# Norms by halves of the tokens, and attention blocks that begin with their scores, in a two-layer hybrid diffusion step

## The chip, the cores and the metric

One core of one Trainium2 chip runs the whole program. The metric is the device time of one execution in microseconds (us). Columns are tokens, partitions are features.

## The reference

One inference step of a backbone of two layers, for 128 context and 512 latent tokens of width 1024. Context and latent tokens have modulation vectors of their own.

```python
def rms_norm(x, g=None):
    y = x * rsqrt(mean(x * x, axis=-1) + NORM_EPS)
    return y if g is None else y * g

def layer(x, cond, p, ctx):
    mod = silu(cond) @ p['w_mod'] + p['b_mod']
    shift1, scale1, gate1, shift2, scale2, gate2 = split(mod, 6)
    h = rms_norm(x, p['norm1_g']) * (1 + scale1) + shift1
    out, ctx_out = mixer(h, p, ctx)
    x = x + gate1 * out
    h2 = rms_norm(x, p['norm2_g']) * (1 + scale2) + shift2
    return x + gate2 * (square(relu(h2 @ p['w_ff1'])) @ p['w_ff2']), ctx_out
```

`mixer` projects h once, feeds Fourier mixing, attention of 8 heads (64 plain and 32 rotary features each; context tokens read context alone, latent tokens read all 640) and gated linear attention from it, and projects the gated sum of the three. After both layers there is one last norm.

## The kernel before

All tokens lie along the free dimension: 640 columns, in two halves of 320 (`HALF`), of which the first holds the 128 context tokens and 192 latent ones. The residual stream `x` is 8 parts of 128 features. Five engines run queues written out by hand, held together by semaphores.

A large product is a *tile* of weights: 512 KB, 8 steps of 128x128. SP streams the tiles into four raw buffers (`RAW`), each load behind the release of the buffer's former tile: a main tile is released by VectorE's split (`w_ready`), a modulation tile by its matmuls (`mod_mm`). ScalarE rounds a tile to its upper part (`split_hi`, L975), VectorE makes the rest (`split_lo`, L1257); there are two split slots, and `split_next(i)` splits tile i + 2 behind tile i. TensorE then makes 8 steps of 3 matmuls (upper by upper, rest by upper, upper by rest) for each half: 48 matmuls of 320 columns (`k_step`, L528) into a pair of PSUM banks. `mm_done` counts finished tiles, `pair_free` the pairs that VectorE has read.

A layer has 116 tiles: 12 of the input projection, 8 of gates (`gates`, L630), 24 of the mixers' projections, 8 of the output (from `OUT0`), 64 of the MLP (from `FF0`), the last 8 of which are added to `x`. The modulation's weights (`mod_pair`, L577: two tiles of eight matmuls of 512 columns, read from the raw buffers) are strewn between them; `modulation(i)` runs those that are due behind tile i.

The norm inside a layer, after the output projection, and the one between the layers, after the MLP, run alike. VectorE adds each finished tile to `x` (`add_to_x`, L1324, three instructions of 128, 192 and 320 columns), ScalarE squares it (`square`, L991), VectorE sums the squares (`add_square`, L1297). Then `bubble` takes the place of further products: TensorE runs a first modulation pair, the mean square (`mean_square`, L598 and L601, eight matmuls with a table of ones) and a second pair. ScalarE takes Ln and Exp (`rsqrt`, L995 and L996, with a load of Exp's table), VectorE scales each part (`norm`, L1309), ScalarE applies scale and shift (L1009) and rounds (L1012), VectorE makes the rest (L1257). `two_products` runs the first two tiles behind the norm, the second by `LAG` = 2 steps behind the first, so that they use each part as it comes.

The attention stage of a layer has 4 pairs of heads by 5 blocks of 128 queries, block 0 being the context. The turn of the finished probabilities of head n is `turn_probs(n)` on TensorE (L639) and `probs_turned(n)` on ScalarE, a copy from PSUM into `pT`. `scores(u)` (L775, L780) makes both heads' scores of a block, VectorE finds the maximum (L1425), ScalarE the exponential and its sum (L1106), VectorE divides (L1429, L1431). `values(u)` (L805) multiplies turned probabilities by values. `query_key_part` makes queries and keys of the next pair of heads, in fifths, under the blocks of the current one (the last pair has none to make). TensorE's order:

```python
for u in range(BLOCKS + 1):
    if u >= 1:
        turn_probs(2 * u - 2)
    if u < BLOCKS:
        scores(u)
    if u >= 1:
        turn_probs(2 * u - 1)
    if u < BLOCKS and u // 5 + 1 < HEADS // 2:
        query_key_part(u // 5 + 1, u % 5)
    if u >= 1:
        values(u - 1)
```

The final norm is scaled by VectorE (L1617), eight parts of 640 columns, each written out by SP.

## Time and profile of the kernel before

| | |
|---|---|
| median of 3 executions | 2179.58 us (2178.24 to 2182.72) |
| the profiled execution | 2178.92 us, of which the span is 2177.1 us |
| TensorE matmuls | 2059.4 us busy, 95% of the span, 14480 instructions |
| VectorE | 952.0 us, 44%, 1669 instructions |
| ScalarE | 752.2 us, 35%, 1362 instructions |
| chain of work that ended last | TensorE 87%, VectorE 7%, ScalarE 3% |

The span runs from the first instruction to the last of the profiled execution; what lies around it makes up the rest of its time. A timeline gives for each group of neighbouring instructions its start, its length, engine, line, what it writes and reads, shapes and count, and in brackets the idle time ahead of it and what ended it. "PEclk" is the share of full speed that TensorE's clock was granted.

### The profile page before, as it was taken

To read this page: it belongs to the slowest core of one execution; us is meant where nothing else is said; L and a number is where in the kernel's file an instruction comes from. 1 tells how busy PE (TensorE), PEld (TensorE's weight loads), DVE (VectorE), ACT (ScalarE), POOL (GpSimd) and SP (SyncE) were. 2 spreads that over 40 slices of the span, in tenths; PEclk is the share of its full clock that TensorE was granted. 3 is DMA by queue.
4 is the path that set the end of the run, shared out by engine and by line. 5 is a ranking of instruction groups with operands and counts; after the bars stand their busy time and mean duration, and the time that the engine had idled before them with its cause. 6 is when DMAs were issued, how large, how long until landed. Compare 5 with 4: busy or idle time off the path is not lost.

```text
span 2177.1 us, 33394 instructions
## 1 busy us (share of the span) xinstructions
PE 2059.4 (95%) x14480; PEld 1886.4 (87%) x14480; DVE 952.0 (44%) x1669; ACT 752.2 (35%) x1362; POOL 22.6 (1%) x45
## 2 busy tenths in 40 slices
PE   5999889999989999999989998999999899999997
PEld 3985578889979999999989755888999799999996
DVE  3245576333453343333443455952344533333334
ACT  4535444222353131322354355442232522222232
POOL 0000000000000000000000000000000000000000
PEclk9999999999999999999999999999999899999998
DMA  8210002453223233333342100115422222222221
GB/s 348 70 49 11 1 25 88 163 188 125 73 84 114 78 107 116 106 100 105 118 136 70 40 1 1 45 56 202 158 80 73 84 79 77 78 68 79 78 78 49
DMA packets 52002, 195.88 MB, mean 90 GB/s; under 512 B 6032, under 2 KB 6096, under 8 KB 51088
## 3 DMA queue, kind: packets, MB, share of 16 engines
q1 hardware_dynamic: 48384, 174.61, 24.0%
q0 software_dynamic: 3472, 19.14, 2.3%
q8 instruction: 115, 1.88, 0.4%
q14 instruction: 31, 0.25, 0.0%
HBM read 187.79 MB, written 5.93 MB: 89 GB/s over the span
## 4 chain that ended last, share of the span: by engine, by line
PE 87%; DVE 7%; ACT 3%; issue 1%; DMA 1%; SPq 0%; ACTq 0%; DVEq 0%
PE ps L528 69%; PE ps L630 3%; PE ps L639 3%; PE ps L775 2%; PE ps L577 2%; PE ps L752 1%; PE ps L780 1%; PE ps L805 1%; DVE w_lo_parts L1257 1%; DVE scratch L1530 1%; DMA scratch<-in_first 1%; DMA w_raw<-in_stream 1%; PE ps L699 1%; ACT scratch L1106 1%; DVE scratch L1431 1%
## 5 line engine op out<-in xcount | busy, mean ns | idle before, releaser
L528 PE MATMUL ps<-h_hi_parts,w_hi_parts 128*128 128x320 f32 x2176 | 507.4, 315 | 17.9 <-DVE h_lo_parts L1257 11.6
L528 PE MATMUL ps<-h_lo_parts,w_hi_parts 128*128 128x320 f32 x2176 | 499.1, 311 | 0.0
L528 PE MATMUL ps<-h_hi_parts,w_lo_parts 128*128 128x320 f32 x2176 | 498.7, 311 | 0.0
L975 ACT CAST w_hi_parts<-w_raw 128x512 fp32r<-128x512 f32 x464 | 263.7, 617 | 497.4 <-PE ps L528 497.4
L1257 DVE TENSOR_TENSOR w_lo_parts<-w_raw,w_hi_parts 128x512 fp32r<-128x512 f32 x464 | 299.0, 686 | 309.9 <-ACT w_hi_parts L975 309.3
L528 PEld LDWEIGHTS ps<-h_hi_parts,w_hi_parts 128*128 128x128 f32 x2176 | 364.8, 189 | 48.4 <-DVE h_lo_parts L1257 21.5
L528 PEld LDWEIGHTS ps<-h_lo_parts,w_hi_parts 128*128 128x128 f32 x2176 | 367.4, 190 | 0.0
L528 PEld LDWEIGHTS ps<-h_hi_parts,w_lo_parts 128*128 128x128 f32 x2176 | 366.8, 189 | 0.0
L528 PE MATMUL ps<-hid_hi_parts,w_hi_parts 128*128 128x320 f32 x1280 | 293.0, 310 | 3.3 <-DVE merged L1572 3.3
L528 PE MATMUL ps<-hid_lo_parts,w_hi_parts 128*128 128x320 f32 x1280 | 291.7, 309 | 0.0
L528 PE MATMUL ps<-hid_hi_parts,w_lo_parts 128*128 128x320 f32 x1280 | 291.6, 309 | 0.0
L1324 DVE SCALAR_TENSOR_TENSOR x<-ps,modulation,x 128x128 f32<-128x128 f32 (+2 forms) x240 | 90.9, 434 | 347.8 <-PE ps L528 330.8
L528 PEld LDWEIGHTS ps<-hid_hi_parts,w_hi_parts 128*128 128x128 f32 x1280 | 213.5, 188 | 13.0 <-issue 9.2
L528 PEld LDWEIGHTS ps<-hid_hi_parts,w_lo_parts 128*128 128x128 f32 x1280 | 214.1, 188 | 0.0
L528 PEld LDWEIGHTS ps<-hid_lo_parts,w_hi_parts 128*128 128x128 f32 x1280 | 213.9, 188 | 0.0
L1599 DVE TENSOR_TENSOR gla_r<-gla_q_k 128x640 f32<-128x640 f32 x64 | 52.8, 825 | 236.9 <-ACT gla_q_k L1228 236.8
L1228 ACT ACTIVATE gla_q_k<-ps 128x640 f32<-128x640 f32 x64 | 45.1, 705 | 252.2 <-PE ps L528 252.2
L630 PE MATMUL ps<-h_hi_parts,w_hi_parts 128*128 128x320 f32 x256 | 83.2, 325 | 0.0
L1425 DVE TENSOR_REDUCE softmax_stats<-ps 128x1 f32<-128x640 f32 (+1 forms) x80 | 53.7, 713 | 61.5 <-PE ps L780 61.3
L639 PEld LDWEIGHTS ps<-tables,scratch 128*128 128x128 f32 x372 | 40.4, 141 | 46.1 <-DVE scratch L1431 27.6
L630 PE MATMUL ps<-h_lo_parts,w_hi_parts 128*128 128x320 f32 x256 | 79.3, 310 | 0.0
L1200 ACT ACTIVATE low_rank_latents<-ps 128x640 f32<-128x640 f32 x32 | 22.5, 703 | 164.2 <-PE ps L528 164.2
(219 smaller groups left out, 1846.0 us busy)
## 6 DMA issues: line engine op xcount, KB each, us to landing
w_raw<-in_stream SPq DMA_DIRECT2D x312, 512.0 KB, 3.6
scratch<-in_first SPq DMA_DIRECT2D x10, 512.0 KB, 14.2
small_weights<-in_small POOLq DMA_DIRECT2D x2, 2048.0 KB, 10.3
h_scratch<-in_first SPq DMA_DIRECT2D x6, 512.0 KB, 17.0
x<-in_xT POOLq DMA_DIRECT2D x2, 1280.0 KB, 11.1
x<-in_xT POOLq DMA_DIRECT2D x8, 320.0 KB, 4.6
x_kept<-x POOLq DMA_DIRECT2D x8, 320.0 KB, 2.5
x<-x_kept POOLq DMA_DIRECT2D x8, 320.0 KB, 4.5
```

Of the source, the lines that this page charges most:

```text
L528: ins = mm(pair(o)[:, h, :], w[:, s % 2, k, :], a[:, k, h * HALF:(h + 1) * HALF], start=(first and n == 0), stop=(last and n == 2))
L577: last = mm(ps[cols:cols + 32, unit_bank(u), :], cs[:, 2 * j + i, :], tiles[i][:, 4 * P * c:4 * P * (c + 1)], start=(j == 0), stop=(j == U ...
L630: last = mm(ps[:, 7 - h, 0:HALF], w[:, s % 2, k, :], a[:, k, h * HALF:(h + 1) * HALF], start=(k == 0 and j == 0), stop=(k == KT - 1 and j ...
L639: return nc.tensor.transpose(out, src, tab(C_ID))
L775: mm(ps[:, 2 * a + j, 0:up - lo], qn[rows, b, i * P:(i + 1) * P], kn[rows, b, lo:up], start=True, stop=False)
L975: copy(wh[:, s % SPLIT, ks, :], raw[:, t % RAW, ks, :]).then_inc(w_hi, 1)
L1200: fn(halves(G[:, 1 + q, :]), pair(o + q), ACT.Sigmoid).then_inc(pair_free[(o + q) % 2], 1)
L1228: fn(halves(gqk[:, q % 2, :]), pair(q), ACT.Relu).then_inc(pair_free[q % 2], 1)
L1257: return tt(dst, full, hi.bitcast(F32), ALU.subtract)
L1324: ins = stt(x[:, k, cols], src, modv[:, gate * KT + k, g:g + 1], x[:, k, cols], ALU.mult, ALU.add)
L1425: v.tensor_reduce(stat[:, 0, n % 4:n % 4 + 1], src, AX.XY, ALU.max, negate=True).then_inc(negmax, 1)
L1599: tt(hid[:, q % 2, :], gqk[:, q % 2, :], gqk[:, q % 2, :], ALU.mult).then_inc(hid_sq, 1)
```

## The change

Norms by halves. The last two tiles ahead of a norm (`last_two`) run all matmuls of half 1, tile by tile, then all of half 0; the two tiles behind it (`first_two`) do the same, half 0 with a lag of 4 steps in place of 2. A mean square covers one half: that of half 1 stands behind step 3 of the first of the two tiles in half 0, that of half 0 behind step 4 of the tiles behind the norm. Additions, squares, the sum of squares, factor and scaling are done by halves. Modulation pairs due at these tiles run behind their half 0. VectorE scales and multiplies by the factor in one instruction, ScalarE adds the shift and rounds in one, VectorE makes the rest in one; the half with context columns takes two instructions of each, for its two sets of vectors. In VectorE's loop over half 1 stand the splits of two weight tiles, the sum of the other half's squares and the last addition; in ScalarE's stand the last square and a split. The first norm of the program keeps its mean square whole and is scaled by halves, its odd parts on VectorE. The final norm is scaled and written out by halves. The stream of weights keeps its order.

Attention. The context block comes last of five (`query_block`). TensorE begins a block with its scores; then it turns the first head of the block before, multiplies values two blocks behind (`pT` has a second buffer in parts of `x`, which aren't in use there), makes queries and keys, and turns the second head. ScalarE follows that order.

The diff, cut: SP first, then TensorE, ScalarE and VectorE. The semaphores and the first norm are left out.

```diff
--- before.py
+++ after.py
+HALVES = (1, 0)
...
+def query_block(u):
+
+    return (u + 1) % 5
...
-        pT = M[:, 6:8, :]
+        pT = (M[:, 6:8, :], x[:, 5:7, :])
...
-            for k in range(KT):
-                sp.wait_ge(fin_y, k + 1)
-                sp.dma_start(yT[:, k, :], M[:, k, :]).then_inc(y_out, 16)
-            sp.wait_ge(y_out, 16 * KT)
+            for n in range(2 * KT):
+                k, cols = n % KT, half_cols(HALVES[n // KT])
+                sp.wait_ge(fin_y, n + 1)
+                sp.dma_start(yT[:, k, cols], M[:, k, cols]).then_inc(y_out, 16)
+            sp.wait_ge(y_out, 32 * KT)
...
+            def half_mean_square(h, n, squared):
+
+                pe.wait_ge(sums, e.at(sums, n))
+                mm(ps[:, 4 + h, 0:HALF], tab(C_ONE), M[:, 0, half_cols(h)], start=True, stop=False)
+                pe.wait_ge(half_squared, e.at(half_squared, squared))
+                mm(ps[:, 4 + h, 0:HALF], tab(C_ONE), M[:, KT - 1, half_cols(h)],
+                   start=False, stop=True).then_inc(meansq, 1)
+
+            def last_two(b, o, i, hi, lo):
+
+                for p, h in enumerate(HALVES):
+                    for j in range(2):
+                        if p == 0:
+                            tile_ready(i + j)
+                            banks_read(o + j)
+                        for k in range(KT):
+                            half_step(o + j, e.layer * PER + i + j, k, h, hi, lo)
+                            if p == 1 and j == 0 and k == 3:
+                                half_mean_square(HALVES[0], 2 * b + 1, 4 * b + 2)
+                        if p == 1:
+                            modulation(i + j)
+
+            def first_two(o, i, n, behind):
+
+                for p, h in enumerate(HALVES):
+                    lag = LAG * (p + 1)
+                    for k in range(KT + lag):
+                        if k < KT:
+                            pe.wait_ge(h_ready, e.at(h_ready, 2 * KT * n + KT * p + k + 1))
+                            if p == 0 and k == 0:
+                                tile_ready(i)
+                                banks_read(o)
+                            first_step(o, i, k, h, p)
+                        if k >= lag:
+                            if p == 0 and k == lag:
+                                tile_ready(i + 1)
+                                banks_read(o + 1)
+                            first_step(o + 1, i + 1, k - lag, h, p)
+                        if behind and p == 0 and k == 4:
+                            half_mean_square(HALVES[1], 2 * n, 4 * n)
+
...
             for e.layer in range(DEPTH):
...
-                two_products(0, 0, hh, hl, h_ready, 0)
+                first_two(0, 0, 0, e.layer > 0)
...
-                for u in range(BLOCKS + 1):
-                    if u >= 1:
-                        turn_probs(2 * u - 2)
+                for u in range(BLOCKS + 2):
                     if u < BLOCKS:
                         scores(u)
-                    if u >= 1:
-                        turn_probs(2 * u - 1)
+                    if 1 <= u <= BLOCKS:
+                        turn_probs(2 * u - 2)
+                    if u >= 2:
+                        values(u - 2)
                     if u < BLOCKS and u // 5 + 1 < HEADS // 2:
                         query_key_part(u // 5 + 1, u % 5)
-                    if u >= 1:
-                        values(u - 1)
+                    if 1 <= u <= BLOCKS:
+                        turn_probs(2 * u - 1)
...
-                bubble(OUT0 + OUT_TILES - 1, 1)
+                last_two(0, O_OUT + OUT_TILES - 2, OUT0 + OUT_TILES - 2, hh, hl)
...
-                            two_products(o, i, hh, hl, h_ready, KT)
+                            first_two(o, i, 1, True)
...
-                bubble(PER - 1, 2)
+                last_two(1, PAIRS - 2, PER - 2, uh, ul)
+            half_mean_square(HALVES[1], 4, 8)
...
+            def last_two(b, i):
+                for j in range(2):
+                    act.wait_ge(half_added, e.at(half_added, 2 * b + j + 1))
+                    half_square(KT - 2 + j, HALVES[0])
+                half_norm_factor(HALVES[0], 2 * b + 1, e.layer)
+                act.wait_ge(pair_free[0], e.at(pair_free[0], (O_OUT + OUT_TILES) // 2 if b == 0 else PAIRS // 2))
+                half_square(KT - 2, HALVES[1])
+                split_next(i)
+                modulation(i)
+            def last_square(b, i):
+                act.wait_ge(pair_free[1], e.at(pair_free[1], (O_OUT + OUT_TILES) // 2 if b == 0 else PAIRS // 2))
+                half_square(KT - 1, HALVES[1])
+                split_next(i)
+                modulation(i)
+            def norm(n, layer, b, i):
+                act.wait_ge(mod_read, 6 * layer + (2 if n == 0 else 5))
+                for p, h in enumerate(HALVES):
+                    for k in range(KT):
+                        act.wait_ge(xhat, e.at(xhat, 2 * KT * n + KT * p + k + 1, layer))
+                        for g, cols in half_groups(h):
+                            ins = fn(hh[:, k, cols], M[:, k, cols], ACT.Identity,
+                                     bias=modv[:, 3 * n * KT + k, g:g + 1])
+                        ins.then_inc(h_hi, 1)
+                        if p == 0 and k == 3:
+                            last_square(b, i)
+                        if p == 0 and k == 5:
+                            act.preload_act_table_set(LN)
+                    if p == 0:
+                        half_norm_factor(HALVES[1], 2 * b + 2, e.layer)
...
                 for u in range(BLOCKS + 1):
                     if u >= 1:
                         probs_turned(2 * u - 2)
-                        probs_turned(2 * u - 1)
                     if u < BLOCKS:
                         exponent(2 * u)
                         exponent(2 * u + 1)
-                        if u // 5 + 1 < HEADS // 2:
-                            query_key_part(u // 5 + 1, u % 5)
+                    if u < BLOCKS and u // 5 + 1 < HEADS // 2:
+                        query_key_part(u // 5 + 1, u % 5)
+                    if u >= 1:
+                        probs_turned(2 * u - 1)
...
+            def half_sum(b, p):
+                cols = half_cols(HALVES[p])
+                dve.wait_ge(half_squared, e.at(half_squared, 4 * b + 2 * p + 1))
+                tt(M[:, 0, cols], M[:, 0, cols], M[:, KT - 2, cols], ALU.add).then_inc(sums, 1)
+            def last_two(b, o, gate):
+                for j in range(2):
+                    dve.wait_ge(half_mm, e.at(half_mm, 2 * b + j + 1))
+                    add_half(KT - 2 + j, o + j, gate, HALVES[0]).then_inc(half_added, 1)
+                    if j == 0:
+                        add_square(KT - 3)
+                half_sum(b, 0)
+                dve.wait_ge(mm_done, e.at(mm_done, done(o)))
+                add_half(KT - 2, o, gate, HALVES[1]).then_inc(pair_free[0], 1)
+            def last_add(o, gate):
+                dve.wait_ge(mm_done, e.at(mm_done, done(o)))
+                add_half(KT - 1, o, gate, HALVES[1]).then_inc(pair_free[1], 1)
+            def norm(n, layer, b, o, i, gate, ahead=2):
+                dve.wait_ge(mod_read, 6 * layer + (2 if n == 0 else 5))
+                for p, h in enumerate(HALVES):
+                    dve.wait_ge(rstd, e.at(rstd, 2 * b + p + 1))
+                    for k in range(KT + ahead):
+                        if k < KT:
+                            for g, cols in half_groups(h):
+                                ins = stt(M[:, k, cols], x[:, k, cols], aff[:, n, k, g:g + 1], R[:, cols],
+                                          ALU.mult, ALU.mult)
+                            ins.then_inc(xhat, 1)
+                        if k >= ahead:
+                            j = k - ahead
+                            dve.wait_ge(h_hi, e.at(h_hi, 2 * KT * n + KT * p + j + 1, layer))
+                            for g, cols in half_groups(h):
+                                ins = stt(hl[:, j, cols], M[:, j, cols], modv[:, 3 * n * KT + j, g:g + 1],
+                                          hh[:, j, cols].bitcast(F32), ALU.add, ALU.subtract)
+                            ins.then_inc(h_ready, 1)
+                        if p == 0 and k == 2:
+                            split_next(i)
+                            modulation(i)
+                        if p == 0 and k == 3:
+                            half_sum(b, 1)
+                        if p == 0 and k == 4:
+                            last_add(o + 1, gate)
+                        if p == 0 and k == 6:
+                            split_next(i + 1)
+                            modulation(i + 1)
...
-            dve.wait_ge(rstd, e.at(rstd, 2))
-            for k in range(KT):
-                g = vec[:, DEPTH * V_N + k:DEPTH * V_N + k + 1]
-                stt(M[:, k, :], x[:, k, :], g, R, ALU.mult, ALU.mult).then_inc(fin_y, 1)
+                last_two(1, PAIRS - 2, 5)
+                if e.layer + 1 < DEPTH:
+                    norm(0, e.layer + 1, 1, PAIRS - 2, PER - 2, 5)
+
+            for p, h in enumerate(HALVES):
+                if p == 1:
+                    last_add(PAIRS - 1, 5)
+                dve.wait_ge(rstd, e.at(rstd, 3 + p))
+                if p == 0:
+                    half_sum(1, 1)
+                for k in range(KT):
+                    g = vec[:, DEPTH * V_N + k:DEPTH * V_N + k + 1]
+                    cols = half_cols(h)
+                    stt(M[:, k, cols], x[:, k, cols], g, R[:, cols], ALU.mult, ALU.mult).then_inc(fin_y, 1)
```

## Rows read from the trace of the kernel before

**Rows 1.** Chain of waits, in order of time: start, us, engine, tile, line, count.
```profile
285.42 7.24 PE ps L630 x48
...
372.64 28.15 PE ps L528 x192
```

**Rows 2.** Timeline of TensorE, norm inside layer 0.
```profile
621.14 1.07 PE L577 MATMUL ps<-w_raw,cond_silu_columns 128*32 128x512 f32 x8
...
624.36 1.24 PE L601 MATMUL ps<-merged,tables 128*128 128x320 f32 x4
628.60 1.94 PE L577 MATMUL ps<-w_raw,cond_silu_columns 128*32 128x512 f32 x8 [3.01 <-DMA w_raw<-in_stream]
632.29 0.90 PE L528 MATMUL ps<-h_hi_parts,w_hi_parts 128*128 128x320 f32 x2 [1.76 <-DVE h_lo_parts L1257]
...
649.49 1.06 PE L577 MATMUL ps<-w_raw,cond_silu_columns 128*32 128x512 f32 x8
```

**Rows 3.** Timelines of VectorE and ScalarE, the same norm.
```profile
621.25 1.13 DVE L1324 SCALAR_TENSOR_TENSOR x<-ps,modulation,x 128x128 f32<-128x128 f32 x3 [3.84 <-PE ps L528]
...
623.70 1.29 DVE L1257 TENSOR_TENSOR w_lo_parts<-w_raw,w_hi_parts 128x512 fp32r<-128x512 f32 x2 [0.58 <-ACT w_hi_parts L975]
628.51 2.30 DVE L1309 TENSOR_TENSOR merged<-x,gla_q_k 128x640 f32<-128x640 f32 x3 [3.52 <-ACT gla_q_k L996]
...
626.44 1.28 ACT L996 ACT_TABLE_LOAD   x1
```

**Rows 4.** Busy time by stretches: stretch, length, busy (count) of each engine, clock, DMA.
```profile
252.00:262.00 10.00, 7.11 (x64) 4.67 (x65) 5.21 (x16) 4.63 (x16) 0.00 (x0) 1.00 0.01 2
262.00:267.00 5.00, 4.59 (x24) 2.20 (x22) 1.69 (x4) 1.12 (x3) 0.00 (x0) 0.66 0.00 0
632.30:638.00 5.70, 5.70 (x19) 5.11 (x20) 4.80 (x7) 5.61 (x10) 0.00 (x0) 0.50 0.40 162
```

**Rows 5.** Groups of VectorE by form: busy us, mean ns, idle before.
```profile
L1324 DVE SCALAR_TENSOR_TENSOR x<-ps,modulation,x 128x128 f32<-128x128 f32 x80 | 28.2, 352 | 347.8 <-PE ps L528 330.8 <-issue 17.0
...
L1478 DVE TENSOR_TENSOR scratch<-gate_prefix_sums 128x320 f32<-128x320 f32 x14 | 6.8, 484 | 0.0
```

**Rows 6.** Timeline of TensorE, norm between the layers.
```profile
1114.88 1.93 PE L577 MATMUL ps<-w_raw,cond_silu_columns 128*32 128x512 f32 x8 [5.16 <-DMA w_raw<-in_stream]
```

**Rows 7.** Timeline of TensorE, attention of layer 0.
```profile
168.26 0.49 PE L775 MATMUL ps<-scratch 64*128 64x128 f32 x4
...
183.99 1.35 PE L775 MATMUL ps<-scratch 64*128 64x320 f32 x8
...
190.37 1.35 PE L775 MATMUL ps<-scratch 64*128 64x320 f32 x8
...
196.28 0.49 PE L775 MATMUL ps<-scratch 64*128 64x128 f32 x4
...
252.69 0.49 PE L775 MATMUL ps<-scratch 64*128 64x128 f32 x4
...
269.70 1.35 PE L775 MATMUL ps<-scratch 64*128 64x320 f32 x8
270.98 0.82 PE L780 MATMUL ps<-scratch,x 32*128 32x320 f32 x8
...
275.61 1.35 PE L775 MATMUL ps<-scratch 64*128 64x320 f32 x8
```

**Rows 8.** Timeline of ScalarE, the same stage.
```profile
274.63 0.22 ACT L1106 ACTIVATION_READ_ACCUMULATOR scratch<-ps,softmax_stats 128x1 f32 x1
```

**Rows 9.** Timeline of all engines, first norm: TensorE's rows.
```profile
43.90 0.90 PE L528 MATMUL ps<-h_hi_parts,w_hi_parts 128*128 128x320 f32 x2 [7.95 <-DVE h_lo_parts L1257]
...
60.71 0.56 PE L528 MATMUL ps<-h_hi_parts,w_hi_parts 128*128 128x320 f32 x2
```

**Rows 10.** Timeline of VectorE, final norm.
```profile
2158.28 1.14 DVE L1324 SCALAR_TENSOR_TENSOR x<-ps,modulation,x 128x128 f32<-128x128 f32 x3 [5.24 <-PE ps L528]
...
2167.22 6.46 DVE L1617 SCALAR_TENSOR_TENSOR merged<-x,vectors,gla_q_k 128x640 f32<-128x640 f32 x8 [7.08 <-ACT gla_q_k L996]
```

More of the change, by code:

```diff
@@ L544, in two_products, with first_step @@
+            def first_step(o, i, k, h, p):
+                s = e.layer * PER + i
+                for n, (w, a) in enumerate(((wh, hh), (wh, hl), (wl, hh))):
+                    last = mm(pair(o)[:, h, :], w[:, s % 2, k, :], a[:, k, half_cols(h)],
+                              start=(k == 0 and n == 0), stop=(k == KT - 1 and n == 2))
+                if k == KT - 1 and p == 1:
+                    last.then_inc(mm_done, 1)
             def two_products(o, i, hi, lo, ready, at0):
@@ L928, in _ @@
                 modulation(OUT0 + 1)
-                for q in range(2, OUT_TILES):
+                for q in range(2, OUT_TILES - 2):
                     tile_ready(OUT0 + q)
@@ L1341, in _ @@
             unit_read(1)
+            first_norm()
             for e.layer in range(DEPTH):
-                if e.layer == 0:
-                    for k in range(KT):
-                        norm_low(0, k)
-                else:
-                    norm(0)
                 for q in range(FRONT_TILES):
@@ L1445, in _ @@
                 dve.wait_ge(ckv_out, e.at(ckv_out, 32))
-                for u in range(BLOCKS + 1):
+                for u in range(BLOCKS + 2):
                     if u < BLOCKS:
```

213 lines of the change are left out of this document (116 added, 97 removed).

## The prediction

> **What bounds the kernel now.** I read the chain of waits first. It is TensorE nearly everywhere: 192 matmuls of 320 columns take 28.15 us, 0.1466 each, so a tile of 48 takes 7.04 and half a tile 3.52. The gate matmuls put three in a row into one bank and 48 of them take 7.24 [rows 1], so a product by halves runs at much the same pace. The diff can win only where TensorE stands: at four norms and in two attention stages.
>
> Then the timelines of a norm. In layer 0 the last output tile is read by VectorE at 621.25 and the first matmul behind the norm starts at 632.29 [rows 2, 3]: 11.0 us, in which TensorE did two modulation pairs and the mean square. The two products behind it end at 649.49, so they take 17.2 instead of 14.08, because the granted clock is 0.50 at first (1.2 GHz instead of 2.4) [rows 2, 4]. The second modulation pair waited 3.01 us for a weight tile [rows 2]; that is the row to keep in mind.
>
> Last the attention stage. A block that also computes queries and keys takes 190.37 - 183.99 = 6.38, with TensorE busy throughout. In a block without that work the next scores start at 275.61, 3.81 behind the end of the last ones (270.98 + 0.82); the whole block takes 275.61 - 269.70 = 5.91 [rows 7].
>
> **Norms inside the kernel, three of them.** I set 0 where the third last tile is done: 621.25 - 2 x 7.04 = 607.17. The old products behind the norm end at 42.3. Now the latent halves of the last two tiles end at 3.52 and 7.04. Their additions, squares and sum are done by 8.1, and TensorE reaches the mean square after 12 more matmuls, at 8.8. Four of its passes took 1.24 [rows 2], and half a mean square has four: 10.0. From there to VectorE the old norm took 628.51 - 625.60 = 2.9 with a table load of 1.28 in it [rows 2, 3]; at half width I take 2.2, so the first factor is there at 12.3, while TensorE has products to 15.3. So far the change does what it says.
>
> Behind that tile stand both modulation pairs, and behind them the first products. Pair one takes 1.07, to 16.4. Pair two's last weight tile takes the raw buffer of the second feed-forward tile, free only when that is split, and the split waits until the last tile is wholly done. Formerly the split was VectorE's first work (623.70 to 624.99) and the pair ran 3.61 later, at 628.60, which is 21.4 on this clock [rows 2, 3]. Now it is queued in VectorE's norm loop, behind its step 6. I cost that queue with operations of 320 columns at a pace of 0.40 to 0.44 (0.48 busy; 640 columns go at 6.46/8 = 0.81) [rows 5, 10]:
> - VectorE starts the loop at 12.5 and waits at step 2 for ScalarE, which first squares and splits a tile: 14.4.
> - One low part 0.44, one split 1.25, five half operations 2.2, the last addition in two pieces 0.68: 19.0.
> - ScalarE squares (0.43), splits (1.13), makes one part: 21.0. VectorE makes a low part and splits (1.29): 22.8.
> - The load takes 3.6, so pair two starts at 26.4. TensorE stood for 10 us, so it takes 1.94 as in the old trace [rows 2]: 28.3.
>
> What queues behind the load on SP, two weight tiles, is wanted only near 50.
>
> The old first products began at 25.1 on this clock; the new ones begin 3 us later. The other half's mean square stands behind 24 of their matmuls: 8 at the slow pace of 0.267, 16 at 0.147, then 1.24: 34.0. Its factor comes at 36.3. Then VectorE has four operations for each of 8 parts, since this half spans context and latent columns. One of 128 columns costs between 0.16 (in proportion to 0.40 for 320) and 0.35 (one that reads PSUM) [rows 5], one of 192 some 0.08 more. I take 0.51 for the two, nearer to the SBUF rows: 16 x 0.51 = 8.2, to 44.5, and 45.0 with the hand-off. Six half steps of 0.44 follow: 47.6, which is 5.3 later than before. Moreover TensorE has only 1.8 us of work between 37.5 and 42.8. In 262 to 267 the clock fell to 0.66 behind a stretch with 7.11 of 10 us busy [rows 4], so I expect a fall here; four paced steps at half the clock cost up to 2.3 more.
>
> The norm between the layers is worse by 2: there the pair already waited 5.16 [rows 6], since POOL's load of the Fourier table is in flight, and POOL would issue it at 19 to 20, behind the last addition. The third norm is like the first. Sum: 5.3 + 5.1 + 7.8 = 18 with the clock held, 25 with falls. I take 22, and 11 to 30 for the range (pair two 2 us earlier each; narrow operations at the PSUM price).
>
> The halved norm changes the exponential's table once more. The row shows 1.28 for it [rows 3]. The Trainium skill ("ScalarE: Activation LUTs", What ACT_TABLE_LOAD costs) puts every switch at some 2.66 us, with a drain. By the page the three second factors and the final one come 1.4 later each, and the sum below would be 5.6 higher. The trace shows no drain, so my sum leaves it out.
>
> **First norm.** Before, ScalarE paced it: products start at 43.90, the third tile at 60.71 [rows 9]. Halves let the first start 1.3 earlier; TensorE then runs 14 matmuls slowly and 82 at 0.147, and the third tile, which waits 2.6 for its split behind the first, comes 1.9 earlier. Bounds 0 and 2.5.
>
> **Final norm.** Zero is 2158.28 - 14.08 = 2144.2. VectorE's last pass ran from 23.0 to 29.5 [rows 10]. New: first half scaled from 13.4 to 16.9, the last addition to 17.6, square, a table change (1.28), logarithm, load, exponential: 21.5; eight half passes of 0.43: 25.0. Gain 4.5, bounds 3.5 and 5.5. The output DMAs are twice as many and half as large; half of them leave while VectorE waits.
>
> **Attention.** The scores now stand ahead of the turn, and the values lag by two blocks, which the second buffer for turned probabilities allows. The next scores wait only for the exponentials, whose last read ends at 274.63 + 0.22 = 274.85, 3.05 behind the scores [rows 7, 8]; ScalarE's copies, now queued ahead of the exponentials, were so in that block too. So they can start at 3.1 instead of 3.81, and a block without query work takes 5.2 instead of 5.91. With it TensorE's own work fills 6.4 as before. Behind the short context block the copies are short and the exponentials 0.4 earlier: 4.7; in it TensorE's work is 4.5. A pair of heads is then 4.7 + 5.2 + 6.4 + 6.4 + 4.5 = 27.2, where the first took 28.0 and the next two 56.4 together [rows 7]: 0.7 (its start waits) and twice 1.0. The last pair, from 252.69 to 285.42 [rows 1, 7], took 32.7; four blocks, a short one and the tail make 27.3: 5.4. Together 8.1 in each layer. The slow clock in 262 to 267 is in the old 32.7 with 1.6; the new start (a full block, then a wait of 2.1) invites such a fall too, so I leave it in: 6.6 net, 13 for both layers. Bounds 8 and 17.
>
> **Sum.** +22 - 13 - 1.9 - 4.5 = +2.6, against the profiled execution's 2178.92 (span 2177.1 and 1.8 around it), which lies 0.7 under the median of 2179.58. Set on the median it gives 2182.2, 0.1% slower. A measurement of this kernel can't tell under 0.2%, 4.4 us, from no change. Gain and loss cancel.
>
> **Rivals.**
> - *The clock holds* (faster): norms +18, attention -16, edges -6.4: 2175. For it: no single wait in the attention stage would exceed 2.1 us. Against: the fall at 262. If besides the weight tile came by 20 instead of 26.4, the norms would cost nothing and the time be some 2160. Against that: the split's place in the queue. Together 0.29.
> - *The second halves starve TensorE* (slower): at 0.35 and 0.43 a part costs VectorE 1.56 instead of 1.02, 4 us more a norm. It decides from 1.1 upward, where VectorE and no longer TensorE at half clock sets the end. Norms +30, attention -10: 2193. For it: 128 columns cost 0.35 from PSUM where 320 cost 0.48 [rows 5]. With mixtures that pass +4.4, 0.35.
> - *A drain behind each table load* (slower): each of four second factors 1.4 later, 2187.8. Against: rows 3. This is the page's rule: 0.03.
>
> **Numbers.** Forecast 0.33, its own range 2176 to 2184; faster 0.29, slower 0.38. The range 2169 to 2193 reaches the first faster case with its bounds and the starved one, and leaves out the weight tile that comes early.
>
> **What would show it.** TensorE standing some 10 us ahead of the second modulation pair in each inner norm, ended by a weight load (under 5, and the norms are overpriced); the second mean square some 6 us behind it; VectorE without gaps in the second halves; scores 5.2 apart in the last heads and 6.4 in query blocks; attention near 110 instead of 117; the last scaling ending 4.5 earlier. If the split of the second feed-forward tile leaves VectorE before 20, I am wrong on the norms; if the clock stays full in the second halves, by up to 2.3 each.

## The result: slower by 0.6%

| | kernel before | changed kernel |
|---|---|---|
| median | 2181.15 us (4 runs, 2178.24 to 2184.14) | 2195.62 us (4 runs, 2191.37 to 2197.46) |
| profiled execution | 2178.92 us, span 2177.1 | 2191.37 us, span 2189.5 |
| ratio | | 1.0061, 95% interval 1.0045 to 1.0077 |

The forecast was 2182.2, its range 2169 to 2193. The profiled execution lies inside that range, the median 2.6 us above it. To see where the 12.4 us between the two spans lie, I compare the start of the same event in both traces: VectorE's split of a weight tile, of which there are 232 in the same order. A stage is what lies between two of them.

| stage | change, us | forecast |
|---|---|---|
| start of the run and first norm | -2.5 | -1.9 |
| attention, layer 0 | -5.9 | -6.6 |
| gates, linear attention, mixing, layer 0 | +3.8 | 0 |
| norm inside layer 0 | +8.3 | +5.3, with a clock fall up to +7.6 |
| norm between the layers | +11.3 | +7.8, up to +10.1 |
| attention, layer 1 | -7.4 | -6.6 |
| gates to mixing, layer 1 | +0.3 | 0 |
| norm inside layer 1 | +9.3 | +5.1, up to +7.4 |
| final norm | -4.9 | -4.5 |
| sum | +12.4 | +2.6 |

The forecast's sum takes +22 for the three inner norms, a value between 18.2 with the clock held and 25.1 with falls.

The norm inside layer 0, TensorE's timeline in the changed kernel (counterparts of [rows 2]; the last three rows are of the other two inner norms):

```profile
611.23 0.70 PE L573 MATMUL ps<-merged,tables 128*128 128x320 f32 x2
...
617.68 1.06 PE L652 MATMUL ps<-w_raw,cond_silu_columns 128*32 128x512 f32 x8
628.99 1.93 PE L652 MATMUL ps<-w_raw,cond_silu_columns 128*32 128x512 f32 x8 [10.24 <-DMA w_raw<-in_stream]
...
635.05 0.70 PE L573 MATMUL ps<-merged,tables 128*128 128x320 f32 x2
635.59 0.70 PE L575 MATMUL ps<-merged,tables 128*128 128x320 f32 x2
...
641.18 0.42 PE L614 MATMUL ps<-h_hi_parts,w_hi_parts 128*128 128x320 f32 x1 [1.38 <-DVE h_lo_parts L1449]
...
652.87 1.06 PE L652 MATMUL ps<-w_raw,cond_silu_columns 128*32 128x512 f32 x8
...
1123.76 1.94 PE L652 MATMUL ps<-w_raw,cond_silu_columns 128*32 128x512 f32 x8 [12.61 <-DMA w_raw<-in_stream]
...
1709.31 1.94 PE L652 MATMUL ps<-w_raw,cond_silu_columns 128*32 128x512 f32 x8 [10.22 <-DMA w_raw<-in_stream]
...
1716.14 0.70 PE L573 MATMUL ps<-merged,tables 128*128 128x320 f32 x2
```

The first row is the early mean square, which the change put under the last products. The third is the wait of 10.24 us for the second modulation pair's weight tile, where the old norm waited 3.01 [rows 2]; behind it stand the second mean square (635.05 and 635.59) and everything that hangs on it. VectorE in the same norm (counterparts of [rows 3]):

```profile
602.59 1.14 DVE L1484 SCALAR_TENSOR_TENSOR x<-ps,modulation,x 128x128 f32<-128x128 f32 x3 [3.84 <-PE ps L547]
...
624.07 1.28 DVE L1360 TENSOR_TENSOR w_lo_parts<-w_raw,w_hi_parts 128x512 fp32r<-128x512 f32 x2
...
638.67 1.87 DVE L1442 SCALAR_TENSOR_TENSOR merged<-x,norm_scales,gla_q_k 128x128 f32<-128x128 f32 x6 [11.47 <-ACT gla_q_k L1058]
...
641.04 0.68 DVE L1442 SCALAR_TENSOR_TENSOR merged<-x,norm_scales,gla_q_k 128x128 f32<-128x128 f32 x2
641.64 0.68 DVE L1449 SCALAR_TENSOR_TENSOR h_lo_parts<-merged,modulation,h_hi_parts 128x128 fp32r<-128x128 f32 x2
...
646.37 1.86 DVE L1449 SCALAR_TENSOR_TENSOR h_lo_parts<-merged,modulation,h_hi_parts 128x128 fp32r<-128x128 f32 x6
```

602.59 is the zero of the prediction's clock in this trace. The split of the second tile, the load's release, ends at 625.35; 3.64 later the pair starts. Then VectorE has nothing for 11.47 us and starts its second loop at 638.67.

The clock in the same stretch (busy time by stretches; columns as in [rows 4]):

```profile
618.00:630.80 12.80, 2.56 (x16) 0.23 (x8) 8.56 (x19) 5.34 (x9) 0.00 (x0) 0.65 0.48 163
630.80:640.00 9.20, 9.01 (x56) 8.38 (x52) 1.33 (x5) 2.89 (x5) 0.00 (x0) 0.93 0.32 115
640.00:653.00 13.00, 11.30 (x52) 9.64 (x56) 9.06 (x29) 7.69 (x18) 0.00 (x0) 0.74 0.00 1
1130.00:1147.00 17.00, 15.03 (x73) 12.98 (x72) 9.64 (x33) 9.37 (x22) 0.00 (x0) 0.80 0.01 2
1716.00:1735.00 19.00, 16.09 (x79) 13.92 (x77) 10.66 (x34) 11.06 (x23) 0.00 (x0) 0.82 0.00 1
```

TensorE is busy for 2.56 of 12.80 us, at a mean clock of 0.65. In the next 9.20 us it is busy nearly throughout and the mean is 0.93. In the second half, where it waits for VectorE part by part, the clock falls again: 0.74. The last two rows are the second halves of the other two norms, 0.80 and 0.82.

Attention, layer 0, TensorE's timeline (counterparts of [rows 7]):

```profile
177.43 1.35 PE L838 MATMUL ps<-scratch 64*128 64x320 f32 x8 [0.73 <-ACT scratch L1212]
183.86 1.35 PE L838 MATMUL ps<-scratch 64*128 64x320 f32 x8
...
259.45 1.35 PE L838 MATMUL ps<-scratch 64*128 64x320 f32 x8 [0.73 <-ACT scratch L1212]
264.65 1.35 PE L838 MATMUL ps<-scratch 64*128 64x320 f32 x8 [0.47 <-ACT scratch L1212]
269.94 0.49 PE L838 MATMUL ps<-scratch 64*128 64x128 f32 x4 [0.56 <-ACT scratch L1212]
```

Blocks of the last heads are 264.65 - 259.45 = 5.20 apart, forecast 5.2; a block with query work takes 6.43, forecast 6.4.

The final norm on VectorE (counterparts of [rows 10]):

```profile
2161.40 1.14 DVE L1484 SCALAR_TENSOR_TENSOR x<-ps,modulation,x 128x128 f32<-128x128 f32 x3 [3.84 <-PE ps L547]
...
2174.77 3.79 DVE L1784 SCALAR_TENSOR_TENSOR merged<-x,vectors,gla_q_k 128x320 f32<-128x320 f32 x8
...
2183.30 3.79 DVE L1784 SCALAR_TENSOR_TENSOR merged<-x,vectors,gla_q_k 128x320 f32<-128x320 f32 x8 [4.16 <-ACT gla_q_k L1058]
```

Its last pass ends 25.7 after the third last tile (2161.40), forecast 25.0; formerly 29.5. So VectorE came 0.7 later than forecast. The span ends 2.45 behind that pass (2187.09 to 2189.54), where it formerly ended 3.45 behind it: the last write, now half as large, gave back 1.0 that the forecast hadn't counted.

### The profile page after: what moved, and what is told of

It reads as the page before. It is cut to its first block, busy times and chain, and to the rows that moved or that the text cites. A ratio compares the mean times of both kernels' runs of the same rounds, so it can differ in the third digit from the quotient of the medians.

```text
span 2189.5 us, 33555 instructions
## 1 busy us (share of the span) xinstructions
PE 2063.9 (94%) x14480; PEld 1893.9 (86%) x14480; DVE 971.1 (44%) x1797; ACT 748.0 (34%) x1390; POOL 22.6 (1%) x45
## 4 chain that ended last, share of the span: by engine, by line
PE 85%; DVE 8%; ACT 3%; DMA 2%; issue 2%; SPq 0%; DVEq 0%; ACTq 0%
PE ps L547 63%; PE ps L692 3%; PE ps L614 2%; PE ps L838 2%; PE ps L565 2%; PE ps L701 2%; PE ps L814 2%; PE ps L652 2%; DMA w_raw<-in_stream 2%; DVE w_lo_parts L1360 1%; PE ps L868 1%; PE ps L843 1%; ACT scratch L1212 1%; DVE scratch L1686 1%; DMA scratch<-in_first 1%
## 5 line engine op out<-in xcount | busy, mean ns | idle before, releaser
L547 PE MATMUL ps<-h_hi_parts,w_hi_parts 128*128 128x320 f32 x1984 | 457.5, 312 | 7.1 <-DVE w_lo_parts L1360 4.9
L547 PE MATMUL ps<-h_hi_parts,w_lo_parts 128*128 128x320 f32 x1984 | 452.7, 309 | 0.0
L547 PE MATMUL ps<-h_lo_parts,w_hi_parts 128*128 128x320 f32 x1984 | 452.5, 309 | 0.0
L547 PEld LDWEIGHTS ps<-h_hi_parts,w_hi_parts 128*128 128x128 f32 x1984 | 331.1, 188 | 29.6 <-issue 19.3
L547 PEld LDWEIGHTS ps<-h_hi_parts,w_lo_parts 128*128 128x128 f32 x1984 | 332.2, 188 | 0.0
L547 PEld LDWEIGHTS ps<-h_lo_parts,w_hi_parts 128*128 128x128 f32 x1984 | 332.1, 188 | 0.0
L547 PE MATMUL ps<-hid_hi_parts,w_hi_parts 128*128 128x320 f32 x1216 | 278.5, 310 | 3.3 <-DVE merged L1728 3.3
L547 PE MATMUL ps<-hid_lo_parts,w_hi_parts 128*128 128x320 f32 x1216 | 277.1, 309 | 0.0
L547 PE MATMUL ps<-hid_hi_parts,w_lo_parts 128*128 128x320 f32 x1216 | 277.0, 309 | 0.0
L692 PE MATMUL ps<-h_hi_parts,w_hi_parts 128*128 128x320 f32 x256 | 83.7, 327 | 0.0
L652 PE MATMUL ps<-w_raw,cond_silu_columns 128*32 128x512 f32 x320 | 45.2, 638 | 37.1 <-DMA w_raw<-in_stream 36.3
L692 PE MATMUL ps<-h_hi_parts,w_lo_parts 128*128 128x320 f32 x256 | 79.7, 311 | 0.0
L692 PE MATMUL ps<-h_lo_parts,w_hi_parts 128*128 128x320 f32 x256 | 79.7, 311 | 0.0
## 6 DMA issues: line engine op xcount, KB each, us to landing
small_weights<-in_small POOLq DMA_DIRECT2D x2, 2048.0 KB, 10.5
```

The source lines that it names most:

```text
L547: ins = mm(pair(o)[:, h, :], w[:, s % 2, k, :], a[:, k, h * HALF:(h + 1) * HALF], start=(first and n == 0), stop=(last and n == 2))
L652: last = mm(ps[cols:cols + 32, unit_bank(u), :], cs[:, 2 * j + i, :], tiles[i][:, 4 * P * c:4 * P * (c + 1)], start=(j == 0), stop=(j == U ...
L692: last = mm(ps[:, 7 - h, 0:HALF], w[:, s % 2, k, :], a[:, k, h * HALF:(h + 1) * HALF], start=(k == 0 and j == 0), stop=(k == KT - 1 and j ...
```

## The experiments

The last three columns are stage changes in us against the profile of before, as above, in the one profile of each kernel; "norms" are the three inner ones, "behind" is what lies between attention and the output projection, both layers. The start, the first and final norms, and places to which modulation pairs were moved stand in none of the three.

| kernel | median, us | ratio to before, interval | attention | behind | norms |
|---|---|---|---|---|---|
| changed kernel | 2195.62 | 1.0061, 1.0045 to 1.0077 | -13.3 | +4.1 | +28.9 |
| attn_only | 2168.22 | 0.9927, 0.9903 to 0.9950 | -13.6 | +3.4 | -2.7 |
| norms_only | 2205.04 | 1.0100, 1.0077 to 1.0123 | +1.7 | +1.1 | +29.0 |
| split_first | 2180.09 | 0.9990, 0.9980 to 1.0001 | -12.2 | +3.5 | +18.4 |
| fill16 | 2191.20 | 1.0045, 1.0028 to 1.0062 | -14.9 | +6.3 | +25.5 |
| pair_late | 2178.31 | 0.9975, 0.9963 to 0.9988 | -13.2 | +5.0 | +13.3 |
| swap_late | 2173.34 | 0.9957, 0.9942 to 0.9972 | -13.4 | +8.8 | +9.2 |
| early | 2181.82 | 0.9990, 0.9978 to 1.0002 | -12.2 | +3.5 | +11.0 |
| early_lag | 2168.66 | 0.9933, 0.9916 to 0.9949 | -14.9 | +5.2 | -3.5 |
| early_lag_swap | 2160.77 | 0.9906, 0.9886 to 0.9926 | -14.9 | +4.9 | -7.6 |
| between | 2154.90 | 0.9880, 0.9860 to 0.9899 | -13.3 | +1.8 | -6.2 |

**The two parts apart.** attn_only is the kernel before with the attention stage of the change; norms_only is the change with the attention stage of before.

> Only the attention stage is changed; all norms are as in the kernel before. Theory (the gain in attention is real, 5.9 and 7.4 us by the two traces, and what was lost in layer 0 behind it, some 3.8 us in three steps, is the clock falling at other places): attention stages shorter by 5.5 to 7.5 each, give-back of 0 to 4, so 2167 to 2173. Rival (scores first shifts stalls into the stages behind attention in every execution): a loss of 3 or more behind both layers' attention stages, 2174 to 2178.

> All norms by halves, the attention stage as in the kernel before. Theory (the norms' price does not depend on attention): first norm 2.5 earlier, the three inner norms 8, 11 and 9 later, the final norm 5 earlier: +21, 2199 to 2203. Rival (part of the 29 us in the inner norms is work that attention pushed there): under +16, below 2196.

Attention alone makes the kernel 0.7% faster, as the theory said; behind attention it lost 0.6 us in layer 0 and 2.8 in layer 1. The norms alone make it 1.0% slower. Their median lies 2 us above the theory's 2203, but its point held: the inner norms cost the same 29 us with either attention.

**The split's place in the queue.** In split_first ScalarE splits the second tile at step 1 of the first loop, ahead of the last square, and VectorE at step 3:

```diff
+                        if p == 0 and k == 1:
+                            split_next(i)
...
                         if p == 0 and k == 3:
-                            last_square(b, i)
...
+                            half_square(KT - 1, HALVES[1])
...
                         if p == 0 and k == 3:
                             half_sum(b, 1)
+                            split_next(i + 1)
...
-                        if p == 0 and k == 6:
-                            split_next(i + 1)
...
```

> The changed kernel; only the place of the split of the second tile behind a norm moves: on ScalarE from step 3 to step 1 of the first loop, ahead of the last square, and on VectorE from step 6 to step 3, ahead of the last addition. Modulation stays where it is. Theory (the load for the second modulation pair waits for this split and takes 3.6 us more): the split leaves VectorE some 5 us earlier, the pair starts 4 to 5 us earlier, the second mean square too: 4 to 5 us less a norm, 2180 to 2185 against 2195.6. Rival (the load is late for another reason, or VectorE's loop is the limit): within 1 us a norm, 2193 to 2197.

VectorE's third last tile and second split in the norm of layer 0 (timeline), then TensorE's second pair:

```profile
600.42 1.13 DVE L1487 SCALAR_TENSOR_TENSOR x<-ps,modulation,x 128x128 f32<-128x128 f32 x3 [3.85 <-PE ps L547]
...
617.80 1.28 DVE L1364 TENSOR_TENSOR w_lo_parts<-w_raw,w_hi_parts 128x512 fp32r<-128x512 f32 x2
```

```profile
622.78 1.93 PE L652 MATMUL ps<-w_raw,cond_silu_columns 128*32 128x512 f32 x8 [6.22 <-DMA w_raw<-in_stream]
```

The third last tile is done at 600.42 in this trace, so the split ends at 18.7 in place of 22.8 and the pair starts at 22.4 in place of 26.4: 4.0 earlier for 4.1. The norms lose 10.5 of their 28.9 us and the median comes to 2180, as the theory said. That this load waits for that split is shown.

**Without the pair.** In pair_late the second pair runs behind the second tile; in early both pairs run ahead of the norm; in each only `mods_after`, which gives each pair its tile, is edited. This is the edit of early:

```diff
-    if i in (OUT0 + KT - 1, PER - 1):
-        return 2 if i < PER - 1 or l == 0 else 0
+    if i in (OUT0 + 1, OUT0 + 2) or (l == 0 and i in (PER - 7, PER - 6)):
+        return 1
```

> The changed kernel with one edit: the second modulation pair of each inner norm moves behind the second tile after the norm, in the order of TensorE and of the stream of weights (layer 0's later pairs move along by one tile). Theory (the wait for that pair's weight tile, 10 to 12.6 us, is the price of the inner norms, and the second mean square and second factor stand behind it): no wait of TensorE for a weight load at the norms, the second mean square 8 to 10 us earlier, each inner norm 8 to 11 us shorter: 2162 to 2170. Rival (VectorE's pace in the second halves and the half clock are the price, the wait only covers time in which TensorE would wait for VectorE anyway): 3 to 5 us shorter a norm, 2180 to 2187.

The truth lay between theory and rival: the wait is gone, and 15.6 of the 28.9 us, where the theory had 24 to 33 and the rival 9 to 15. The next wait stands behind it (timelines of TensorE, then of VectorE in pair_late, norm of layer 0):

```profile
621.85 0.63 PE L616 MATMUL ps<-h_hi_parts,w_hi_parts 128*128 128x320 f32 x1 [3.67 <-DVE w_lo_parts L1362]
626.02 0.74 PE L575 MATMUL ps<-merged,tables 128*128 128x320 f32 x2
```

```profile
629.68 1.87 DVE L1444 SCALAR_TENSOR_TENSOR merged<-x,norm_scales,gla_q_k 128x128 f32<-128x128 f32 x6 [6.03 <-ACT gla_q_k L1060]
```

TensorE waits for the same split, now as the second tile's own weights, and the second mean square is queued behind that wait; VectorE then stands for 6.03. The 13.3 us that are left hold 4.7 at the input projection of layer 1, which the moved unit's turn held up; 2.7 of it is one wait (total, times, longest):

```profile
PE ps L731 <- DVE modulation L1385: 2.7, 1, 2.7
```

> The changed kernel with both modulation pairs of each inner norm moved ahead of the norm (behind output tiles 1 and 2, and behind the MLP's seventh and sixth last tile), in TensorE's order and in the stream. In pair_late TensorE still waited 3.7 us at each norm, now for the split of the second tile, which stands at step 6 of VectorE's loop. Theory (that split, not modulation, is next in line, so the norms stay as in pair_late, and the 4.7 us that pair_late lost in layer 1's input projection came from the moved unit's turn): pair_late less 4.7, plus some 3 for pairs that now run where nothing hides them: 2174 to 2179. Rival (the pairs themselves delay the norms): 2166 to 2172.

early missed both ranges: its median lies 3 us above the theory's 2179. Its norms cost 11.0, where pair_late's without the input projection cost 8.6, so the pairs themselves weren't what delayed them. The pairs now run in the open, +2.3 in each output projection and +3.3 in the MLP of layer 0, 7.8 in place of the 3 that I had taken.

**Mean square ahead of the second tile.** early_lag is early with a lag of 5 in the first half:

```diff
-                    lag = LAG * (p + 1)
+                    lag = (5, 4)[p]
```

> The kernel early with one number changed: in the first half behind a norm the second tile follows the first by 5 steps in place of 2, so that the second mean square stands ahead of the wait for the second tile's split. Theory (the chain is split of the second tile, second mean square, second factor, second loop): VectorE's gap of 6 us ahead of the second loop shrinks to about 1.5, 4 to 4.5 us less a norm: 2161 to 2167. Rival (the second tile's steps are then late, TensorE becomes the limit): 0 to 2 a norm, 2171 to 2177.

VectorE's second loop in the norm of layer 0 (timelines, first of early, then of early_lag):

```profile
633.45 1.87 DVE L1442 SCALAR_TENSOR_TENSOR merged<-x,norm_scales,gla_q_k 128x128 f32<-128x128 f32 x6 [6.58 <-ACT gla_q_k L1058]
```

```profile
628.51 1.87 DVE L1442 SCALAR_TENSOR_TENSOR merged<-x,norm_scales,gla_q_k 128x128 f32<-128x128 f32 x6 [2.60 <-ACT gla_q_k L1058]
```

The theory held for the norms: the gap ahead of the second loop, 6.58 in early, is 2.60, and the norms go from +11.0 to -3.5, 4.8 each. The median is 1.7 us above the theory's 2167. So the chain runs from the split over the second mean square and the second factor to the second loop: with the mean square ahead of the wait for the split, the loop no longer waits for it.

**Order of the halves.** swap_late and early_lag_swap are pair_late and early_lag with `HALVES = (0, 1)`.

> The kernel pair_late with the order of the halves exchanged: the half with context columns, which needs two instructions for each step on VectorE and ScalarE, goes first, the purely latent half second. Theory (a part of the mixed half costs VectorE 1.18 us, of the latent half 0.92): the first loop 1.5 to 2 us longer, the second 2 shorter, and TensorE better fed at the end: 0 to 2 us a norm less than pair_late, so up to 6 below it. Rival (the order is indifferent, since the first factor's delay passes through to the second): within 1 us of pair_late.

> The kernel early_lag with the order of the halves exchanged. The second loop on VectorE takes 8 parts of 0.92 us in place of 1.18, TensorE is fed faster behind the second mean square. Theory: 1 to 2 us less a norm, 2156 to 2163. Rival (the longer first loop delays the second mean square by as much): within 1.5 us of early_lag.

Both times the norms gain some 4 us together, 1.4 each. That fits the theory that the half with two instructions for each step is better placed first, under TensorE's other work. The medians differ by more, 5.0 and 7.9; where the rest lies the one profile of each doesn't show.

**The clock.** fill and fill16 add matmuls with the table of ones ahead of the second pair, 28 and 16:

```diff
+                    if n > MOD_FROM[s]:
+                        for j in range(16):
+                            mm(ps[:, 4, 0:HALF], tab(C_ONE), cst[:, C_ID:C_ID + HALF], start=True, stop=True)
                     mod_pair(n)
```

> The changed kernel with 28 more matmuls of 320 columns (a table with ones, into a bank not in use) ahead of the second modulation pair of each inner norm, some 8 us of work in a wait of 10 to 12.6. What is computed is unchanged. Theory (the wait lets the clock fall, which costs the pair 0.87 us and the first products some 0.6, while the fall in the second halves comes from the sparse work there): clock full when the pair starts, 1.2 to 1.5 us less a norm, 2189 to 2193 against 2195.6. Rival (the second halves fall because of the wait): 3 or more a norm, 2187 or less. Other rival: the clock costs nothing, since VectorE paces the norm: 2195 or more.

fill missed, since I had taken the filling to be half as long as it was: it outlasted the wait and the median was 2199.83 (ratio 1.0081, 1.0063 to 1.0099).

> As fill, with 16 in place of 28 extra matmuls: those ran as two passes of 0.274 us each, so 28 filled 15.3 us and outlasted the wait, 16 fill 8.8 us of the 10 to 12.6. Theory: clock full when the pair starts, 0.9 us for the pair and 0.6 for the first products, the fall in the second halves stays: 1 to 1.5 us less a norm, 2190 to 2193. Rival (the second halves' fall goes with the wait): 3 or more a norm, 2187 or less.

fill16, TensorE in the norm of layer 0 (timeline, then busy time by stretches):

```profile
615.60 8.88 PE L670 MATMUL ps<-tables 128*128 128x320 f32 x32
626.09 1.07 PE L652 MATMUL ps<-w_raw,cond_silu_columns 128*32 128x512 f32 x8 [1.61 <-DMA w_raw<-in_stream]
```

```profile
618.00:630.00 12.00, 10.39 (x53) 7.33 (x52) 5.48 (x12) 4.78 (x8) 0.00 (x0) 1.00 0.50 181
630.00:640.00 10.00, 7.96 (x43) 6.69 (x42) 5.67 (x20) 6.03 (x14) 0.00 (x0) 0.91 0.15 60
640.00:660.00 20.00, 17.45 (x105) 15.00 (x103) 10.33 (x23) 8.87 (x17) 0.00 (x0) 0.87 0.32 105
```

The pair runs in 1.07 and the clock is full until 630. The norms lose 3.4 us together, 1.1 each, as the theory said, and the clock still falls in the second half. So the clock that the wait costs is worth about 1 us a norm, and the fall in the second half doesn't depend on it: there TensorE still waits for VectorE, busy for 7.96 of 10.00 us, and the clock is 0.91.

**Before once more.**

> The kernel before once more, for a second profile. In seven of eight profiles with the new attention the clock fell for 3.4 us at a wait of 2.8 us some 80 us behind attention in layer 0, where the one profile of before held it. Theory (the fall at this wait is chance from execution to execution, and the first profile of before was a fortunate one): this execution takes some 2182 to 2185, and its extra time over 2178.9 lies in falls at such waits, among them that one. Rival (the new attention causes the falls): no fall there, and stage times as in the first profile within 1 us.

It took 2185.61, 0.6 above the theory's 2185. The wait for ScalarE some 80 us behind attention, first profile of before, then in the second (timelines of TensorE):

```profile
370.22 2.42 PE L907 MATMUL ps<-gate_prefix_sums,tables 128*128 128x320 f32 x8 [2.77 <-ACT gate_prefix_sums L1184]
```

```profile
372.02 3.90 PE L907 MATMUL ps<-gate_prefix_sums,tables 128*128 128x320 f32 x8 [2.77 <-ACT gate_prefix_sums L1184]
```

The same wait of 2.77 in the same kernel: behind it eight matmuls take 2.42 at full clock in one execution and 3.90 in the other. The second profile is 6.6 us longer, +2.6 in the attention stages and +4.4 behind layer 0's, and nothing else moved by more than 0.5. So the first profile of before, on which the prediction rests, was a fortunate one: of 50 further executions of that kernel five were as fast as its 2178.92.

**A version that beats both.** between runs both pairs in the gap between the two halves of the first two tiles (the stream keeps its order), with the lag of 5 and the mixed half first. The main edit, cut:

```diff
...
+                    if behind and p == 0:
+                        s = e.layer * PER + i - 1
+                        for m in range(MOD_FROM[s], MOD_FROM[s + 1]):
+                            mod_pair(m)
...
```

> The changed kernel with three edits: both modulation pairs of an inner norm run between the two halves of the two tiles behind it, where TensorE waits for the second factor; the second tile follows by 5 steps there; the mixed half goes first. Theory: the norms as in early_lag_swap, and the pairs, which cost that kernel some 7.8 us at open places (2.3 + 3.3 + 2.3), run in the gap ahead of the second half: 2152 to 2159. Rival (the second pair's tile lands only at 26 us after the third last tile, later than TensorE could begin the second half, and holds it up): 2158 to 2166.

TensorE's row in the norm of layer 0 (zero 600.27), then the stretch ahead of it and the one around it:

```profile
631.22 1.92 PE L656 MATMUL ps<-w_raw,cond_silu_columns 128*32 128x512 f32 x16
```

```profile
618.00:630.00 12.00, 9.64 (x42) 7.92 (x43) 9.39 (x28) 8.69 (x18) 0.00 (x0) 0.72 0.24 81
630.00:640.00 10.00, 10.00 (x72) 8.37 (x71) 6.77 (x14) 5.46 (x10) 0.00 (x0) 1.00 0.56 210
```

Both pairs run without a wait, TensorE is busy throughout, and the clock stays full in the second half. In the first half, where it waits for VectorE, the clock is still 0.72. The norms cost 6.2 us less than before, and the pairs nothing elsewhere: 2154.9, 1.2% faster than before and the fastest of all.

## Why the prediction was wrong

**Which steps failed.** Two terms of the sum: the inner norms, put at +22, cost +28.9, and the stages behind attention, put at 0, cost +4.1. The other terms came within 0.6 us. Together the sum was short by 9.8. The median was short by 13.4. The other 3.6 come from the step from profile to median: I took 0.66, and the changed kernel's median lies 4.25 above its profiled execution.

**The steps in the inner norms up to the second factor were right, one by one.** On the prediction's clock, in layer 0: first mean square forecast 8.8, measured 8.6; first factor 12.3 and 12.2; second tile split 22.8 and 22.8; second pair 26.4 and 26.4, done 28.3 and 28.3; second mean square done 34.0 and 33.7; second factor 36.3 and 36.1.

**What failed there is the price of the second half.** VectorE's operations on SBUF by width, changed kernel (groups by form: busy us, mean ns, idle before):

```profile
L1442 DVE SCALAR_TENSOR_TENSOR merged<-x,norm_scales,gla_q_k 128x320 f32<-128x320 f32 x24 | 12.6, 547 | 0.0
L1442 DVE SCALAR_TENSOR_TENSOR merged<-x,norm_scales,gla_q_k 128x192 f32<-128x192 f32 x24 | 10.0, 415 | 0.0
L1442 DVE SCALAR_TENSOR_TENSOR merged<-x,norm_scales,gla_q_k 128x128 f32<-128x128 f32 x24 | 8.4, 349 | 37.6 <-ACT gla_q_k L1058 37.6
```

Three terms:
- I took 0.51 us for the pair of operations of 128 and 192 columns; the pairs come 0.60 apart (641.04, 641.64). One of 128 columns takes 0.349, about what it takes with a PSUM operand [rows 5], where I had leaned to a price in proportion to the width. VectorE ends at 45.6 in place of 45.0. The Trainium skill ("VectorE: DVE Perf Modes", The TRN2 errata) says that SBUF operations pay a fixed extra cost per instruction and gives (N+151)/0.96 ns for an addition of two f32 tensors; by it a split operation is an estimated 0.16 dearer than the whole one. The trace agrees in kind: 0.349 + 0.415 against 0.547 for 320 columns, 0.22 dearer.
- The forecast took a value between a held clock (+18) and falls (+25). The clock fell in the second half of all three norms; counting the falls in full would have added 3.1. With falls the working gives 49.9 for the end in layer 0; measured is 50.3 (652.87).
- Between the layers and in layer 1 the norms were another 1 to 2 us dearer than that. In layer 1, 0.8 of it lies ahead of the second mean square, which comes 6.83 behind the start of the pair (1709.31 to 1716.14) where layer 0 takes 6.06 (628.99 to 635.05). The rest isn't taken apart. One slip: 5.3 and 2 give 7.3 for the norm between the layers, and I wrote 7.8.

Together +28.9 for +22: 6.9 of the 9.8 us by which the sum was short.

**The rest is the clock elsewhere.** Attention came to -13.3 for -13, the final norm to -4.9 for -4.5 (by luck in part, since two misses there cancel), the first norm to -1.9 for -1.9 (and -0.6 at the start of the run, which moves by up to 3.5 from one profile to the next). But 4.1 us were lost behind attention, in stages that the change leaves alone, 3.8 of them in layer 0. Two stretches there, in the kernel before:

```profile
290.00:312.00 22.00, 19.13 (x162) 17.93 (x164) 17.16 (x35) 9.56 (x16) 0.70 (x1) 0.92 0.12 36
355.00:385.00 30.00, 27.23 (x193) 24.00 (x193) 13.89 (x21) 18.53 (x27) 1.10 (x2) 1.00 0.29 98
```

And the same places in the changed kernel:

```profile
282.00:306.00 24.00, 21.11 (x180) 19.80 (x179) 17.98 (x38) 9.56 (x16) 0.70 (x1) 0.86 0.10 34
349.00:380.00 31.00, 28.23 (x190) 24.41 (x189) 12.96 (x19) 18.10 (x26) 1.10 (x2) 0.94 0.28 96
```

Taken as the length times what the clock lacks to full, that is 1.8 and 0 before, 3.4 and 1.9 in the changed kernel: an estimated 3.5 of the 3.8. attn_only has a loss there too (3.4), and the second profile of before has 4.4 where the first had none. No row of the prediction stood for such a loss. I had set the sum on one profile and on a median that lay 0.7 above it. Medians of the same kernel over 13 to 19 runs were 2181.7 to 2184.1, its runs 2176 to 2189, and the changed kernel's median lies 4.2 over its own profiled execution. A range built from one fortunate profile needed some 4 us more at its upper end; 2195.6 lies 2.6 above it.

**The rivals.** That the second halves starve TensorE, at +30 and -10 for 2193, came nearest: a part costs 1.19 (the rival had 1.56), above the 1.1 from which it was to decide, the norms cost 28.9, and attention with what was lost behind it gave -9.2. Its mechanism is only half of it: TensorE waits for each part until 646, then it is behind at the half clock. That the clock holds is refuted in the norms. The drain behind a table load is not seen; ScalarE's timeline in the changed kernel:

```profile
612.51 0.53 ACT L1057 ACTIVATE gla_q_k<-ps,zero_and_eps 128x320 f32<-128x320 f32 x1 [1.71 <-PE ps L575]
613.05 1.28 ACT L1058 ACT_TABLE_LOAD   x1
614.35 0.47 ACT L1058 ACTIVATE gla_q_k<-gla_q_k 128x320 f32<-128x320 f32 x1
```

The exponential starts 0.02 behind the load and ends the factor at 614.82. That the norms cost nothing if the weight tile came early is refuted by pair_late: the same split, as the second tile's weights, holds the second mean square.

**What stays open.** Whether the new attention makes falls behind it likelier. Eleven profiles with it lost 1.8 to 8.8 there in both layers together, three with the old one 0 to 4.4. At the wait shown above and its like in layer 1 (2.77 to 3.05 us), the eight matmuls behind took 3.26 us or more in 18 of 22 cases with the new attention and in 1 of 6 with the old; in all others they took 2.42. So chance is at work, since the same kernel shows both, but these counts speak for a share of the new attention in the 4.1. Why it should have one isn't shown.

## What to carry to other kernels

When a stage is cut in halves, write down for each engine what is queued between the halves, and which transfer waits for it: here one weight split at step 6 of a loop held a load, the load held TensorE's queue, and the queue held the second half's sum. Moving queue entries that nothing needs soon (the modulation pairs) into the gap ahead of the second half, together with a longer lag and the other order of the halves, took the inner norms from +28.9 to -6.2 us. And before a sum of a few us is set on a profile, read a second profile of the same kernel.

## What the runs showed of the hardware

- The same wait of 2.77 us in the same kernel was followed by full clock in one execution and by 3.90 in place of 2.42 us for eight matmuls in the other.
- With the new attention that wait, and the one like it in layer 1, was followed by slowed matmuls in 18 of 22 cases, with the old one in 1 of 6.
- A matmul of 320 columns with plain f32 operands shows as two instructions in the trace: 16 matmuls of the program gave 32 instructions and 8.88 us, 0.555 for each of the 16, where one with the rounded operands of the products takes 0.147.
- A VectorE scalar_tensor_tensor on SBUF operands took 0.349, 0.415 and 0.547 us for 128, 192 and 320 columns. A straight line through these gives an estimated 0.22 us that don't depend on the width.
